# Conv stage: gated inputs made inside the taps, mean summed tile by tile, two gates after the variance, output products in two halves of the tokens

### What is the reference?

```python
def odd_layer(x, buf, norm, w_in, b_in, conv_w, conv_b, ln_w, ln_b, w_out):
    h = rmsnorm(x, norm)                                   # 1024 channels
    p = h @ w_in + b_in                                    # three parts of 1024
    u = p[..., :CONV_C] * jax.nn.sigmoid(p[..., CONV_C:2 * CONV_C])
    g = p[..., 2 * CONV_C:]
    ext = jnp.concatenate([buf.astype(u.dtype), u], axis=1)
    y = causal_depthwise_conv(ext, conv_w) + conv_b        # 31 taps
    y = jax.nn.silu(layernorm(y, ln_w, ln_b)) * jax.nn.silu(g)
    return x + y @ w_out, ext[:, -(CONV_W - 1):]
...
y_prompt = rmsnorm(xp, final_norm)
y_sample = rmsnorm(xs, final_norm)
```

### What was edited?

- `glu(t + 1)` is called within the taps of tile t, ahead of tap 18, instead of ahead of all taps of tile t.
- The mean is summed as tiles are finished: tiles 0 to 4 behind the projections, 5, 6 and 7 among the gates; the sample columns of tiles 1 to 7 come in short products of their own. The variance is summed in bank 6, so it doesn't wait for bank 7.
- Gates 6 and 7 go behind the variance's sums on TensorE; their sigmoids and products go between those of the first two tiles.
- The mix is reordered: affine into `sq`, gate times affine, then times the sigmoid, with four buffers for the sigmoid.
- The output product, the residual, the squares and the final gain are done for tokens 0:131 and then for 131:261. Six of the eight squares are summed on VectorE ahead of TensorE. The final gain is one VectorE operation a tile and half; GpSimd does nothing of it. The store of yT is three transfers, one of the first half and two of the second.

```diff
-rs, sw = sb("crs", P, OC), H2[:, :, 0:OC]
+rs, fsq = sb("crs", P, OC), H2[:, :, 0:OC]
+sw = [work_view(KT * OC + i * OC, OC)[0] for i in range(4)]
...
-DT = CW - PT
+DT, GLU_AT = CW - PT, 18
+HALVES = [(0, OC // 2 + 1), (OC // 2 + 1, OC)]
+FB, fa, FS = [bank[0][:, P + P + 8:], bank[1][:, P + P + 8:]], sg[0][0][:, 0:OC], KT - 3
...
-        for lo, hi, made, first in ((0, 3, "v_f", 0), (3, FT, "v_f", 0), (FT, KT, "p_f", FT)):
-            sp.wait_ge(Z[made], hi - first)
-            sp.dma_start(A["yT"][:, lo:hi, :], sq[:, lo:hi, :]).then_inc(stored, 16)
+        for h, first, last in ((0, 0, KT), (1, 0, KT // 2), (1, KT // 2, KT)):
+            lo, hi = HALVES[h]
+            sp.wait_ge(Z["v_f"], KT * h + last)
+            sp.dma_start(A["yT"][:, first:last, lo:hi], sq[:, first:last, lo:hi]).then_inc(stored, 16)
...
         def mean(t):
             pe.wait_ge(Z["v_y"], t + 1)
-            if t == KT - 1:
-                pe.wait_ge(Z["v_ysm"], 1)
-            return nc.tensor.matmul(MB[:, 0:OC], ones, Y[:, t, :], start=(t == 0), stop=(t == KT - 1), skip_group_check=True)
+            n = OWN if t else OC
+            return nc.tensor.matmul(MB[:, 0:n], ones, Y[:, t, 0:n], start=(t == 0), stop=(t == KT - 1), skip_group_check=True)
+
+        def sample_mean(t):
+            return nc.tensor.matmul(MB[:, OWN:OC], ones, Y[:, t, OWN:OC], start=False, stop=(t == KT - 1), skip_group_check=True)
 
         def gate(t):
             if t == 0:
@@ -1797,46 +1803,65 @@
                 project(t, j, UV[t % 2][j], 0).then_inc(Z["s_proj"], 1)
             if t:
                 taps(t - 1)
+            if t >= 3:
+                mean(t - 3)
         for t in range(2):
             gate(t)
         taps(KT - 1)
+        mean(KT - 3)
 
         for t in range(2, 5):
             gate(t)
+        mean(KT - 2)
         pe.wait_ge(Z["v_ysm"], 1)
         for t in range(KT):
-            mm = mean(t)
-        mm.then_inc(Z["s_mean"], 1)
+            sample_mean(t)
+        mean(KT - 1).then_inc(Z["s_mean"], 1)
         gate(5)
-        gate(6)
+        pe.wait_ge(Z["v_c"], KT)
         for t in range(KT):
             pe.wait_ge(Z["a_sq"], t + 1)
-            if t == 0:
-                pe.wait_ge(Z["v_g"], 6)
-            mm = nc.tensor.matmul(bank[7][:, 0:OC], ones, sq[:, t, :], start=(t == 0), stop=(t == KT - 1), skip_group_check=True)
+            mm = nc.tensor.matmul(MB[:, 0:OC], ones, sq[:, t, :], start=(t == 0), stop=(t == KT - 1), skip_group_check=True)
         mm.then_inc(Z["s_var"], 1)
+        gate(6)
         gate(7)
         pe.wait_ge(Z["d_wo"], 16)
         pe.wait_ge(Z["a_ln"], 2)
 
-        def out(t, x):
-            pe.wait_ge(Z["v_m"], x + 1)
-            return nc.tensor.matmul(bank[t][:, 0:OC], WO2[:, x, t * P:(t + 1) * P], Y[:, x, :], start=(x == 0), stop=(x == KT - 1), skip_group_check=True)
-
-        pe.wait_ge(Z["v_g"], KT)
+        def final_sums(h):
+            lo, hi = HALVES[h]
+            pe.wait_ge(Z["v_fa"], FS * (h + 1))
+            pe.wait_ge(Z["v_x"], KT + h + 1)
+            nc.tensor.matmul(FB[h][:, 0:hi - lo], ones, fa[:, lo:hi], start=True, stop=False, skip_group_check=True)
+            for t in range(FS + 1, KT):
+                pe.wait_ge(Z["a_sq"], KT + KT * h + t + 1)
+                mm = nc.tensor.matmul(FB[h][:, 0:hi - lo], ones, fsq[:, t, lo:hi], start=False, stop=(t == KT - 1), skip_group_check=True)
+            mm.then_inc(Z["s_fs"], 1)
+
+        def out(h, t, x):
+            lo, hi = HALVES[h]
+            if h == 0:
+                pe.wait_ge(Z["v_m"], x + 1)
+            return nc.tensor.matmul(bank[t][:, lo:hi], WO2[:, x, t * P:(t + 1) * P], Y[:, x, lo:hi], start=(x == 0), stop=(x == KT - 1), skip_group_check=True)
 
         for x in range(KT // 2):
-            for t in range(KT):
-                out(t, x)
+            for t in (0, 1, 2, 3, 6, 7, 4, 5):
+                if x == 0 and t in GB:
+                    pe.wait_ge(Z["v_g"], max(g + 1 for g in range(KT) if GB[g] == t))
+                out(0, t, x)
         for t in range(KT):
             for x in range(KT // 2, KT):
-                mm = out(t, x)
+                mm = out(0, t, x)
             mm.then_inc(Z["s_o"], 1)
         for t in range(KT):
-            pe.wait_ge(Z["a_sq"], KT + t + 1)
-            pe.wait_ge(Z["v_x"], 1)
-            mm = nc.tensor.matmul(bank[0][:, 0:OC], ones, sw[:, t, :], start=(t == 0), stop=(t == KT - 1), skip_group_check=True)
-        mm.then_inc(Z["s_fs"], 1)
+            for x in range(KT):
+                if t == 3 and x == 0:
+                    final_sums(0)
+                if x == 0:
+                    pe.wait_ge(Z["v_x"], t + 1)
+                mm = out(1, t, x)
+            mm.then_inc(Z["s_o"], 1)
+        final_sums(1)
...
-        swish_gate(6)
         tables(act, LN_EXP)
         act.wait_ge(Z["s_var"], 1)
-        nc.scalar.activation(rs[:], bank[7][:, 0:OC], ACT.Ln, scale=1.0 / D, bias=eps_of(E_LN)).then_inc(Z["a_ln"], 1)
+        nc.scalar.activation(rs[:], MB[:, 0:OC], ACT.Ln, scale=1.0 / D, bias=eps_of(E_LN)).then_inc(Z["a_ln"], 1)
         act.wait_ge(Z["a_ln"], 1)
         nc.scalar.activation(rs[:], rs[:], ACT.Exp, scale=-0.5).then_inc(Z["a_ln"], 1)
         tables(act, SIGMOID_TANH)
-        swish_gate(7)
+        act.wait_ge(stored, 16 * (STORED_GLA + KT))
         for t in range(KT):
             act.wait_ge(Z["v_n"], t + 1)
-            nc.scalar.activation(sw[:, t, :], Y[:, t, :], ACT.Sigmoid, scale=lw[:, t:t + 1], bias=lb[:, t:t + 1]).then_inc(Z["a_sw"], 1)
+            if t >= len(sw):
+                act.wait_ge(Z["v_m"], t + 1 - len(sw))
+            nc.scalar.activation(sw[t % len(sw)], Y[:, t, :], ACT.Sigmoid, scale=lw[:, t:t + 1], bias=lb[:, t:t + 1]).then_inc(Z["a_sw"], 1)
+            if t < 2:
+                swish_gate(6 + t)
         tables(act, LN_EXP)
+
+        def final_squares(h, t):
+            lo, hi = HALVES[h]
+            act.wait_ge(Z["v_x"], KT * h + t + 1)
+            nc.scalar.activation(fsq[:, t, lo:hi], X2[:, t, H0 + lo:H0 + hi], ACT.Square).then_inc(Z["a_sq"], 1)
+
+        def final_rstd(h):
+            lo, hi = HALVES[h]
+            act.wait_ge(Z["s_fs"], h + 1)
+            nc.scalar.activation(rs[:, lo:hi], FB[h][:, 0:hi - lo], ACT.Ln, scale=1.0 / D, bias=eps_of(E_RMS)).then_inc(Z["a_ln"], 1)
+            act.wait_ge(Z["a_ln"], 2 * h + 3)
+            nc.scalar.activation(rs[:, lo:hi], rs[:, lo:hi], ACT.Exp, scale=-0.5).then_inc(Z["a_ln"], 1)
+
         for t in range(KT):
-            act.wait_ge(Z["v_x"], t + 1)
-            nc.scalar.activation(sw[:, t, :], X2[:, t, H0:MC], ACT.Square).then_inc(Z["a_sq"], 1)
-        act.wait_ge(Z["s_fs"], 1)
-        nc.scalar.activation(rs[:], bank[0][:, 0:OC], ACT.Ln, scale=1.0 / D, bias=eps_of(E_RMS)).then_inc(Z["a_ln"], 1)
-        act.wait_ge(Z["a_ln"], 3)
-        nc.scalar.activation(rs[:], rs[:], ACT.Exp, scale=-0.5).then_inc(Z["a_ln"], 1)
+            final_squares(0, t)
+        for t in range(2):
+            final_squares(1, t)
+        final_rstd(0)
+        for t in range(2, KT):
+            final_squares(1, t)
+        final_rstd(1)
...
+                if d == GLU_AT and t + 1 < KT:
+                    glu(t + 1)
...
-            if t + 1 < KT:
-                glu(t + 1)
...
-        for t in range(4, KT - 1):
-            gate(t)
+        gate(4)
+        gate(5)
         dve.wait_ge(Z["a_ln"], 2)
 
         def normalise(t):
             nc.vector.tensor_tensor(Y[:, t, :], Y[:, t, :], rs[:], ALU.mult).then_inc(Z["v_n"], 1)
 
         normalise(0)
-        gate(KT - 1)
         for t in range(KT):
 
             if t + 1 < KT:
                 normalise(t + 1)
+            dve.wait_ge(Z["v_n"], t + 1)
+            nc.vector.tensor_scalar(sq[:, t, :], Y[:, t, :], lw[:, t:t + 1], lb[:, t:t + 1], ALU.mult, ALU.add).then_inc(Z["v_z"], 1)
+            dve.wait_ge(Z["v_g"], t + 1)
+            dve.wait_ge(Z["v_z"], t + 1)
+            nc.vector.tensor_tensor(GT[:, t, :], GT[:, t, :], sq[:, t, :], ALU.mult).then_inc(Z["v_gs"], 1)
+            dve.wait_ge(Z["v_gs"], t + 1)
             dve.wait_ge(Z["a_sw"], t + 1)
-            nc.vector.tensor_scalar(Y[:, t, :], Y[:, t, :], lw[:, t:t + 1], lb[:, t:t + 1], ALU.mult, ALU.add).then_inc(Z["v_z"], 1)
-            dve.wait_ge(Z["v_g"], t + 1)
-            nc.vector.tensor_tensor(GT[:, t, :], GT[:, t, :], sw[:, t, :], ALU.mult).then_inc(Z["v_gs"], 1)
-            dve.wait_ge(Z["v_z"], t + 1)
-            dve.wait_ge(Z["v_gs"], t + 1)
-            nc.vector.tensor_tensor(Y[:, t, :], Y[:, t, :], GT[:, t, :], ALU.mult).then_inc(Z["v_m"], 1)
+            nc.vector.tensor_tensor(Y[:, t, :], GT[:, t, :], sw[t % len(sw)], ALU.mult).then_inc(Z["v_m"], 1)
+            if t < 2:
+                gate(6 + t)
+
+        def residual(h, t):
+            lo, hi = HALVES[h]
+            dve.wait_ge(Z["s_o"], KT * h + t + 1)
```

(47 more changed lines are left out.)

### What did one profiled run look like?

One profiled execution on the slowest core, in us unless ns is written; L12 is line 12 of the kernel. 1 busy time (PEld: TensorE's weight loads), 2 busy tenths in 40 slices (PEclk: granted clock), 3 DMA queues, 4 the chain that ended last, 5 costly groups with the idle time before them and its releaser, 6 DMA issues. The chain is left out here.

```text
span 1036.8 us, 20389 instructions; the slowest of 8 cores (1027.7 to 1036.8 us)
## 1 busy us (share of the span) xinstructions
PE 925.6 (89%) x8566; PEld 699.5 (67%) x8566; DVE 490.9 (47%) x1060; ACT 343.3 (33%) x719; POOL 268.2 (26%) x596
## 2 busy tenths in 40 slices
PE   4998999999599999999998998988976898997886
PEld 3554548777477777777776765666755676775775
DVE  1222342366438374556637275231236112999742
ACT  3333322455225353525343353231123212220141
POOL 0000000107464373818181452705300000000003
PEclk9899899999799999999999998998968699998999
DMA  8499210102221203040201342241127284000001
GB/s 255 158 307 315 69 36 1 41 12 62 31 62 23 73 12 82 1 94 2 53 2 22 98 107 65 69 115 33 22 87 286 59 303 163 3 2 7 0 1 42
DMA packets 88928, 82.32 MB, mean 79 GB/s; under 512 B 64610, under 2 KB 81028, under 8 KB 87172
## 3 DMA queue, kind: packets, MB, share of 16 engines
q1 hardware_dynamic: 86388, 72.09, 24.0%
q10 hardware_dynamic: 2448, 8.91, 2.8%
HBM read 74.41 MB, written 6.58 MB: 78 GB/s over the span
## 5 line engine op out<-in xcount | busy, mean ns | idle before, releaser
L1411 POOL TENSOR_TENSOR It<-IL,X 128x126 f32<-128x126 f32 (+22 forms) x279 | 115.7, 415 | 232.8 <-DMA IL<-tmp_LX 211.6
L781 PE MATMUL bank<-block_lora_state,projection_weights 128*128 128x257 f32 x576 | 139.9, 393 | 1.5 <-PEq L105 1.5
L1414 POOL TENSOR_TENSOR X<-X,It 128x126 f32<-128x126 f32 (+22 forms) x279 | 122.2, 438 | 21.9
L781 PEld LDWEIGHTS bank<-block_lora_state,projection_weights 128*128 128x128 f32 x576 | 108.0, 193 | 21.1 <-issue 4.5
L781 PE MATMUL bank<-odd_block,projection_weights 128*128 128x257 f32 x432 | 102.2, 386 | 2.3 <-DVE vx L1200 1.8
L781 PEld LDWEIGHTS bank<-odd_block,projection_weights 128*128 128x128 f32 x432 | 79.4, 189 | 16.8 <-DVE vx L1200 2.2
L1929 DVE SCALAR_TENSOR_TENSOR work<-work,ccw 128x256 f32<-128x256 f32 x192 | 76.8, 479 | 0.0
L1069 ACT ACTIVATE tmp<-bank,rpar 128x256 f32<-128x256 f32 x64 | 30.1, 471 | 140.0 <-PE bank L781 140.0
L820 PE MATMUL bank<-Hm,projection_weights 128*128 128x293 f32 (+1 forms) x272 | 74.4, 427 | 1.7 <-ACT work L1094 1.0
L296 PE MATMUL bank<-Wkg,xT 128*128 128x272 f32 x224 | 61.3, 430 | 10.5 <-DMA xT<-in_xp 10.3
L820 PEld LDWEIGHTS bank<-Hm,projection_weights 128*128 128x128 f32 (+1 forms) x272 | 50.0, 189 | 19.6 <-issue 5.4
(11 more groups left out here) (320 smaller groups left out, 1544.2 us busy)
## 6 DMA issues: line engine op xcount, KB each, us to landing
projection_weights<-in_w_gla ACTq DMA_DIRECT2D x17, 512.0 KB
Wc<-in_w_odd SPq DMA_DIRECT2D x5, 1536.0 KB, 16.7
xk<-in_xt SPq DMA_DIRECT2D x6, 1024.0 KB, 10.0
xT<-in_xp SPq DMA_DIRECT2D x6, 1024.0 KB, 12.9
projection_weights<-in_w_rk SPq DMA_DIRECT2D x1, 4608.0 KB, 27.5
IL<-tmp_LX SPq DMA_DIRECT2D x18, 256.0 KB, 4.1
projection_weights<-in_w_odd SPq DMA_DIRECT2D x1, 4608.0 KB, 29.9
block_lora_state<-in_xp SPq DMA_DIRECT2D x4, 1028.0 KB, 7.2
```

Of the source, the lines that this page charges most:

```text
L781: mm = nc.tensor.matmul(pj(j)[:, 0:nproj], W[:, j, k * P:(k + 1) * P], rhs[:, k, :], start=(k == 0), stop=(k == KT - 1))
L1411: nc.gpsimd.tensor_tensor(It[:, 0:mc, 0:w], IL[:, j:j + 1, j + 1:INV].to_broadcast([P, mc, w]), X2[:, 0:mc, j:j + 1].to_broadcast([P, mc, ...
L1414: nc.gpsimd.tensor_tensor(X2[:, 0:mc, j + 1:INV], X2[:, 0:mc, j + 1:INV], It[:, 0:mc, 0:w], ALU.add).then_inc(p_inv, 1)
```

### How fast was the old version?

| what | value |
|---|---|
| time, median of 3 runs | 1040.93 us (1038.52 to 1041.19) |
| profiled execution | 1038.7 us, span 1036.8 us on core 7, the slowest |
| TensorE busy over the whole span | 925.6 us, 89% |
| conv stage from 880 to 1037 us | taps on VectorE to 974.3, output products from 996.6 to 1025.0, last arithmetic to about 1032.8 |
| TensorE clock 940:950, 950:960, 970:980 | 0.84, 0.82, 0.83 of full speed; 1.00 in the stretches between and up to 1030 |
| VectorE, one tile of 128x261 | normalise 425 ns, affine 411 ns, gate product 423 ns, mix 432 ns, from start to end; the next one starts some 0.34 us after it |
| ScalarE table load | 1283 ns |

### What happened to the run time?

Run time went down by 0.57%.

The changed kernel took 1034.66 us (median; 1032.29 to 1067.62) beside 1042.2 us of the kernel before in the same runs. The ratio is 0.9943, with a 95% interval of 0.9917 to 0.9969: 0.6% faster, 5.9 us of 1040.93.

What follows compares the result with a forecast made beforehand. VectorE's taps bind the serial conv stage to 974.3 us, output products to 1025.0, sums, gain and store to 1036.8. Gaining 3 us by the products' end and 3.5 to 4 behind, about 7 in all, gives 1034.0 us, range 1030.5 to 1038.0.

Steps and rivals of the forecast that it cites:

- 3 us were forecast: End of the output products: all products, slowed by the mix wait and halving, end near 1022 us, 3 us gained.
- the lower clock: TensorE in the output products: a lower clock after the 2.5 us idle for the mix could cost 2 us.
- The early taps move the mean by 5.4 us, not 7: Conv stage: VectorE gains about 7 us, but TensorE's late gated input and gates let the mean gain only 5.4 us.
- VectorE ends its taps near 967 us: VectorE in the conv taps: starting before the second gated input, it ends about 7 us earlier, near 967 us.
- Short sample means take 1.5 us: TensorE ahead of the mean's end: the short sample means take some 1.5 us.
- The variance ends 8.9 us sooner, the products can start 8 us sooner, and TensorE then idles 2.5 us for the mix: Variance ends at 981.5 instead of 990.35 us; products start at 988.6 instead of 996.6; last mix near 999.1, idle about 2.5.
- the forecast's terms: Pass of output products: products 30.2 us, TensorE's idle for the mix about 2.5 us, first-half sums 0.7 us.
- Half-width instructions cost little: Output products: 131 columns take some 0.118 us an instruction, all products 30.2 us instead of 28.4.
- the rival: Output products: unhidden weight loads hold 256 instructions to 0.19 us, 48.6 us; kernel about 1052 us; slower was given 0.05.
- Sums, gain and store end sooner by 3.5 to 4 us: Behind the products: sums 3.54 us become about 0.9, gain 1.9 instead of 3.3; 3.5 to 4 us gained.
- The store keeps its 4.0 us: Final store at the kernel's end: it takes 4.0 us as before.

### Why the prediction came out right, and where its steps missed

The forecast was 1034.0 us, some 7 us faster; measured were 1034.66 us and a ratio of 0.9943, 5.9 us. In the stage itself, from the end of the second gated input to the end of the core, the slowest core gained 7.3 us and the median of the eight 6.6 us. That time and forecast lie within 0.7 us is partly luck: the last product came 3.8 us sooner where 3 us were forecast, against it stood longer stores on some cores, and the lower clock, a possible cost of 2 us, stayed away.

**Main cause.** VectorE starts its taps without waiting for the second tile's projection. Before, TensorE waited 2.9 us for the last taps and then ran the mean at a lower clock, 5.3 us for sixteen instructions. Now it goes from its gates into the mean without a wait and at full clock, so the mean is there 5.2 us sooner. In the kernel before, with the early inputs alone, the mean came 4.7 us sooner. With the early inputs alone taken out of the changed kernel, the mean came 2.3 us later and the median stage was 4.7 us longer (154.4 instead of 149.7 us), 1.7 us of it, on six of the eight cores, by a lower clock in the gate behind the wait; the mean summed tile by tile still brought it 2.8 us ahead of the kernel before. So the two parts overlap, and the early inputs are the larger one. (Timed as a whole, that kernel, 0.9953 [0.9903, 1.0004] of the time before, can't be told from the changed one.)

The variance comes another 3.5 us sooner by waiting for one gate of 3.5 us instead of two, but most of that is slack: with a gate put back ahead of it the last mix came only 1.0 us later. Up to the last product 4.9 us are given back (two gates ahead of the products instead of one +3.5, a pass of products longer by 4.1, a wait of 2.7 us gone), and 3.5 us are won behind it.

**The early taps move the mean by 5.4 us, not 7.** Right, 5.2 us, together with the mean summed tile by tile. The last gated input ended 68.7 us into the stage in both kernels, and the gates behind it bound TensorE, as forecast.

**VectorE ends its taps near 967 us.** Wrong by some 3 us, 2.4 of them by a wait that was left out: 972.8 us in a trace that runs 2.9 us late, so 969.9 us. TensorE's first gates ran at a granted clock of 0.55 behind their 5.4 us wait for the last gated input, and VectorE, now early, waited 2.39 us for the first gate's sigmoid between its taps. This cost nothing, as TensorE reached the sample means only at 975.3 us.

**Short sample means take 1.5 us.** 1.68 us, 105 ns each for 5 columns. The Trainium skill (TensorE: Matmul & The Clock Gate, LDWEIGHTS) gives a weight load as its columns over 1.2 GHz; by it 128 columns are an estimated 107 ns. The trace's pace of 105 ns is close to that. That weight loads set this pace is not shown, and from start to end one of these took 192 ns.

**The variance ends 8.9 us sooner, the products can start 8 us sooner, and TensorE then idles 2.5 us for the mix.** Right: 8.7, 7.9 and 2.4 us. The whole pass of products took 32.5 us, where the forecast's terms add up to 33.4 us.

**Half-width instructions cost little.** The pace was right: 29.9 us of products for the forecast 30.2, so the rival, by which weight loads hold each instruction to 0.19 us, didn't come. But the step missed what half width does to the overlap with the mix, and so what whole width would have gained. With output products and final norm over all tokens at once (whole tokens, below), all else as changed, the stage took 145.2 us on the slowest core and 145.4 us at the median, 4.3 us less, and the ratio to the kernel before was 0.9895 [0.9874, 0.9917] instead of 0.9943 [0.9917, 0.9969]. The products of the first four channel tiles into all eight banks give TensorE 14.2 us of work while VectorE mixes; half width gives 7.6 us, and the 2.4 us wait is the difference that VectorE's pace leaves. The halving made the pass 4.3 us longer, 32.5 instead of 28.2 us.

**Sums, gain and store end sooner by 3.5 to 4 us.** The size was right on the slowest core, 3.5 us: residual, square and sums took 1.2 us for the forecast 0.9, the gain 2.2 us for 1.9. But only a part belongs to the halves. The arithmetic behind the products took 7.8 us before, 6.0 us with whole tokens and 4.2 us with halves. So 1.8 us come from summing six squares on VectorE and the one-pass gain together, and 1.8 us from the halves, which the longer store took back: at the median of the eight cores it is 9.2 us from the last product to the end with halves and with whole tokens alike.

**The store keeps its 4.0 us.** Right on the slowest core, 4.0 us, and mis-sized for others: 5.6 to 6.9 us on four of the eight, and 3.2 to 3.4 us on all eight with whole tokens. This is why the median core gained 6.6 and not 7.3 us. Why some cores store at 90 GB/s for a while and others don't stays open.

**A lower clock behind the wait could cost 2 us.** It did not come in the changed kernel's profile (1.00 on all eight cores in the first 12 us from the last mix on). Why not stays open. It came in its neighbours: with gate 6 ahead of the variance on seven cores, 1.7 us each, and with the early input alone on six, 1.4 to 3.1 us; with the gated inputs ahead of the taps again on four, 1.5 to 1.7 us.

### What carries over to other kernels?

When one engine is made to finish earlier, look at the engine that takes over and at what holds it: here taps that start some 7 us sooner became 5 us at the mean, and the rest fell into slack. Before an output product is cut into halves to shorten its end, count what the wide instructions cover while their inputs still come in, and what run length the store is left with; moving sums off the last chain won as much arithmetic, 1.8 us, and cost nothing in the products or the store. When the noise ahead of a stage is as large as the effect, time the stage from a point that the change doesn't touch, on all cores. One profiled execution of each kernel, as here, doesn't tell how often a lower clock or a slow store comes.

### What did the runs show of the hardware?

- TensorE's clock fell on all eight cores of all six profiles behind the waits of 5.4 and 7.6 us for the last gated input (0.50 to 0.59 in the 4.7 us behind them). In the kernel before it was low on all eight in the mean, too (0.55 to 0.71), behind waits of 2.4 to 3.1 us. Elsewhere it fell or held behind much the same wait of 2.4 to 2.8 us. With the same 2.7 us wait ahead of the products, the granted clock fell on one of eight cores before and on six of eight with only the early input added. Behind the 2.4 us of waits for the last mixes it fell on none of eight in the changed kernel, and on four of eight with the gated inputs put ahead of the taps again; behind 2.8 us with gate 6 ahead of the variance, on seven of eight. With no wait, whole tokens, it held on all eight. The stretches are at 0.50 or 1.00 or a mean of both, so at 1.2 or 2.4 GHz; the Trainium skill (TensorE: Matmul & The Clock Gate, What's actually happening) names the same two levels. A short wait therefore costs itself and, on some cores and not on others, up to 3.1 us more; what decides it stays open.
- The final store moved mostly 340 to 440 GB/s in runs of 2 and 3 KB, and at best some 300 GB/s in runs of 520 and 524 bytes, on some cores falling to 80 to 110 GB/s. That the length of the runs is the cause is not shown: no run changed it alone, and with only the early input added to the kernel before, in long runs, two cores fell to some 200 to 300 GB/s toward the end of the store and took 5.3 and 5.4 us. The Trainium skill (DMA: Bandwidth & Descriptors, Specifications) puts the least size for line rate at 512 bytes. Just above that size these stores did not reach the rate of the long ones; the measurement decides.
